# First mixer of a two-block network: another order of the input products, with the recurrence set-up placed between the last ones

## What was changed

The order of the input products becomes keys, queries, values, gate, Fourier input, and the weight stream is reordered to fit. The norms' sums and the rates move beside the value products, the rows and key products of the set-up go between the gate halves and ahead of the Fourier input, whose halves and the channel transform follow them. The decay matrices move from `xn` to `spare`, the attention matrices and decayed queries from a work area to ring buffer 1. So the modulation chunks use two buffers (2 and 0) in turn where they had three, and the first `w_up` chunk (buffer 1) is loaded only after the last output product of the recurrence. The low part of weight chunk 3 goes from VectorE to GpSimd; ScalarE changes its function table more often.

```diff
@@ -96,7 +96,7 @@
-USES = [("ada0", 4), ("kv", 8), ("q", 2), ("z", 2), ("u", 2), ("dft_w", 2), ("vtok", 4), ("ktok", 4), ("ada1", 3), ("dft_b", 4),
+USES = [("ada0", 4), ("kv", 4), ("q", 2), ("v", 4), ("z", 2), ("u", 2), ("dft_w", 2), ("vtok", 4), ("ktok", 4), ("ada1", 3), ("dft_b", 4),
         ("ada1b", 5), ("ada2", 1), ("dft_y", 2), ("ada2b", 7),
@@ -160,7 +160,7 @@
             free[first[f"ada{part}"] + c] = ("dense_full", ada_use(use, part, max(0, 2 * c - 1)) + 1)
-    for c, last in enumerate((4, 8, 10, 12, 14)):
+    for c, last in enumerate((4, 6, 10, 12, 14)):
         free[first["w_in"] + c] = ("dense_full", use["kv"] + last)
@@ -186,7 +186,7 @@
     held_until = {(first["w_out"], 3): ("vn_mm", 1), (first["w_out"] + 1, 0): ("ds_mm", 6),
-                  (first["w_up"], 1): ("vn_mm", 1), (first["w_up"] + 1, 2): ("o_mm", 4),
+                  (first["w_up"], 1): ("o_mm", 4), (first["w_up"] + 1, 2): ("o_mm", 4),
                   (first["w_out"] + 1, LOAD_SLOTS): ("vn_mm", 8)}
@@ -201,7 +201,7 @@
             elif name in ("ada1", "ada2"):
-                r = (c + (1 if name == "ada1" else 2)) % (LOAD_SLOTS - 1)
+                r = (2, 0)[c % 2]
             elif name == "w_out_b":
@@ -221,7 +221,7 @@
     by_dve = [(first[name] + c, half) for name, chunks in (
-        ("w_in", (0, 3, 4)), ("w_out", (1,)), ("w_up", (1,)), ("w_in_a", range(1, 6)), ("w_out_a", range(2)), ("ple0", (1,)),
+        ("w_in", (0, 4)), ("w_out", (1,)), ("w_up", (1,)), ("w_in_a", range(1, 6)), ("w_out_a", range(2)), ("ple0", (1,)),
         ("w_in_b", (1,)), ("w_in_y", range(2)), ("ple1", (1,))) for c in chunks for half in range(2)]
@@ -338,16 +338,15 @@
-    amat = grouped(xn[:].rearrange("p k s t -> p (k s t)"))
+    amat = grouped(spare[:])
     tmat = grouped(ring[LOAD_SLOTS][:])
...
     side = wk("oT").rearrange("p (u h t) -> p u h t", u=4, h=HEADS)
-    p5, p6 = grouped(ring[1][:, 3072:4096]), grouped(ring[2][:, 0:2048])
+    p5, p6 = grouped(blocks), grouped(ring[2][:, 0:2048])
     vnew = ring[2][:, 2048:3072].rearrange("p (d h t) -> p d h t", d=2, h=HEADS)
     kd = ring[0][:, 0:3072].rearrange("p (e h t) -> p e h t", e=6, h=HEADS)
-    attnT = wk("dtmp", 2048).rearrange("p (e h t) -> p e h t", e=4, h=HEADS)
-    qd = wk("dtmp", 2048, 2048).rearrange("p (e h t) -> p e h t", e=4, h=HEADS)
+    attnT, qd = (ring[1][:, 2048 * i:2048 * i + 2048].rearrange("p (e h t) -> p e h t", e=4, h=HEADS) for i in range(2))
     xv = [wk("vc").rearrange("p (u h t) -> p u h t", u=4, h=HEADS), vtok]
@@ -849,9 +848,6 @@
                 key_step(k, (i,))
-        for i in range(4, 8):
-            dense_split(USE["kv"] + i, [(FIRST["w_in"] + i // 4, i % 4)], both)
@@ -866,27 +862,26 @@
-        def four(stage, c):
-            for b in range(2):
-                dense_split(USE[stage] + b, [(FIRST["w_in"] + c, 2 * b + i) for i in range(2)], x_lat)
-                if stage != "q":
-                    for a in {("z", 0): (0, 1), ("z", 1): (2, 3), ("u", 0): (4, 5)}.get((stage, b), ()):
-                        sums_qk(a)
-        four("q", 2)
-        four("z", 3)
-        four("u", 4)
-        w_fourier = arrived(pe, FIRST["fourier"])
+        def latent_half(stage, c, b):
+            dense_split(USE[stage] + b, [(FIRST["w_in"] + c, 2 * b + i) for i in range(2)], x_lat)
+        for b in range(2):
+            latent_half("q", 1, b)
+            if b == 0:
+                sums_qk(0)
+                sums_qk(1)
+        for i in range(4):
+            dense_split(USE["v"] + i, [(FIRST["w_in"] + 2, i)], both)
+            if i < 2:
+                sums_qk(2 * i + 2)
+                sums_qk(2 * i + 3)
...
             at, size = FOURIER[name]
-            return w_fourier[:, at + a:at + a + (n or size)]
-        def token_major(stage, x, readers={}):
+            return ring[SLOT[FIRST["fourier"]]][:, at + a:at + a + (n or size)]
+        def token_major(stage, x):
             for u in range(4):
-                if u in readers:
-                    pe.wait_ge(S[readers[u][0]], readers[u][1])
                 s, half = u // 2, u % 2
@@ -894,19 +889,11 @@
-        for x, name in enumerate(("cos_c", "nsin_c")):
-            dense(USE["dft_w"] + x, [(0, 512, [(fo(name), fo("w_f"))])])
...
-        for n in (USE["u"], USE["u"] + 1):
-            released(pe, n)
-        pe.wait_ge(S["gate_cols"], 1)
-        pe.wait_ge(S["qk_norm"], 6)
@@ -916,7 +903,7 @@
             d, u = e % 2, token_of(e // 2, e % 2)
-            b = bank[(0, 1, 2, 3, 6, 7, 0, 1)[e]]
+            b = bank[row_bank[e]]
             signal(heads(b, lambda h: glog[:, u, 4 * d + h:4 * d + h + 1].to_broadcast([P, P]), lambda h: cums[d]), "g_rows")
@@ -924,40 +911,54 @@
                 pe.wait_ge(S["qd_exp"], e - 3)
-            b = bank[(0, 1, 2, 3, 6, 7, 0, 1)[e]]
+            b = bank[row_bank[e]]
             signal(heads(b, lambda h: beta[:, u, h:h + 1].to_broadcast([P, P]), lambda h: ident), "b_rows")
-        key_products(0, 4)
-        key_products(1, 5)
-        for n in (USE["dft_w"], USE["dft_w"] + 1):
-            released(pe, n)
+        row_bank = (6, 0, 7, 1, 6, 2, 7, 3)
+        pe.wait_ge(S["gate_cols"], 1)
+        pe.wait_ge(S["qk_norm"], 6)
         rates = glog.rearrange("p u c -> p (u c)")
...
         decay_rows(0)
-        for e in (1, 2, 3):
-            decay_rows(e)
+        released(pe, USE["v"] + 2)
+        decay_rows(1)
+        key_products(0, 4)
+        key_products(1, 5)
+        pe.wait_ge(S["gate_cols"], 2)
+        decay_rows(2)
         beta_rows(0)
-        decay_rows(4)
-        pe.wait_ge(S["gate_cols"], 2)
-        decay_rows(5)
+        latent_half("z", 3, 0)
+        released(pe, USE["v"] + 3)
+        decay_rows(3)
         beta_rows(2)
         pe.wait_ge(S["at_ready"], 1)
+        decay_rows(4)
+        latent_half("z", 3, 1)
+        released(pe, USE["z"])
+        decay_rows(5)
+        pe.wait_ge(S["at_ready"], 3)
         decay_rows(6)
-        pe.wait_ge(S["at_ready"], 2)
+        beta_rows(4)
+        released(pe, USE["z"] + 1)
         decay_rows(7)
-        pe.wait_ge(S["at_ready"], 3)
-        key_products(2, 2)
-        beta_rows(4)
         pe.wait_ge(S["at_ready"], 4)
-        key_products(3, 3)
+        key_products(2, 4)
+        key_products(3, 5)
         beta_rows(6)
+        latent_half("u", 4, 0)
+        latent_half("u", 4, 1)
+        arrived(pe, FIRST["fourier"])
+        pe.wait_ge(S["qd_exp"], 4)
+        for x, name in enumerate(("cos_c", "nsin_c")):
+            dense(USE["dft_w"] + x, [(0, 512, [(fo(name), fo("w_f"))])])
+        pe.wait_ge(S["at_ready"], 8)
         query_products(2, 4)
...
-        token_major("vtok", vc, {0: ("at_ready", 7), 1: ("qd_exp", 4), 2: ("at_ready", 8)})
+        token_major("vtok", vc)
         token_major("ktok", kc)
@@ -1574,44 +1575,47 @@
+        def silu(x, use):
+            released(act, use)
+            signal(act.activation(x, x, ACT.Silu), "silu_ready")
+        def root_qk(a):
+            if a >= 2:
+                act.wait_ge(S["qk_norm"], a - 1)
+            root(bank[4 + a % 2][:], bank[6 + a % 2][:], 1.0, "qk_ss", "qk_rstd")
         functions(SILU)
-        for i in range(8):
-            if i == 7:
-                split_next()
-            released(act, USE["kv"] + i)
-            x = (kc if i < 4 else vc)[:, i % 4]
-            signal(act.activation(x, x, ACT.Silu), "silu_ready")
-            if i == 3:
-                split_next()
-        for b in range(2):
-            if b:
-                split_next()
-            released(act, USE["q"] + b)
-            signal(act.activation(qc[:, 2 * b:2 * b + 2], qc[:, 2 * b:2 * b + 2], ACT.Silu), "silu_ready")
+        for i in range(4):
+            silu(kc[:, i], USE["kv"] + i)
+        split_next()
         act.wait_ge(S["ab_dve"], 1)
...
         signal(act.activation(gtmp[1], gtmp[1], ACT.Exp, scale=-1.0), "ab_act")
+        for a in range(2):
+            root_qk(a)
+        functions(SILU)
+        for b in range(2):
+            silu(qc[:, 2 * b:2 * b + 2], USE["q"] + b)
+        split_next()
+        functions(LN_EXP)
+        for a in range(2, 6):
+            root_qk(a)
+        functions(SILU)
+        for i in range(3):
+            silu(vc[:, i], USE["v"] + i)
+        split_next()
+        silu(vc[:, 3], USE["v"] + 3)
+        functions(LN_EXP)
...
-        for a in range(6):
-            if a == 4:
-                to_sbuf("u", 0, wk("oT", 512))
-            if a >= 2:
-                act.wait_ge(S["qk_norm"], a - 1)
-            root(bank[4 + a % 2][:], bank[6 + a % 2][:], 1.0, "qk_ss", "qk_rstd")
-            if a in (0, 1):
-                to_sbuf("z", a, wk("zs", 512, 512 * a))
-        to_sbuf("u", 1, wk("oT", 512, 512))
-        for x in range(2):
-            to_sbuf("dft_w", x, fo_w[:, x])
@@ -1620,15 +1624,21 @@
             d, u = e % 2, token_of(e // 2, e % 2)
+            if e in (3, 5):
+                to_sbuf("z", e // 4, wk("zs", 512, 512 * (e // 4)))
             if e >= 4:
```

(81 more changed lines are left out.)

## The program it belongs to

```python
def mixer_inputs(h, w_in_l, conv_l, a_log_l, dt_bias_l):
    p = h @ w_in_l
    u = p[..., :o1]
    qkv = jax.nn.silu(dwconv1d(p[..., o1:o2], conv_l))
    z = p[..., o2:o3]
    ab = p[..., o3:].astype(jnp.float32).reshape(bsz, length, 4, GDN_HEADS)
    ...

def gated_delta_chunked(q, k, v, beta, g, s0):
    ...
    gc = jnp.cumsum(chunks_s(g), axis=-1)
    diff = gc[..., :, None] - gc[..., None, :]
    decay = jnp.where(lower, jnp.exp(jnp.where(lower, diff, 0.0)), 0.0)
    kb = kc * bc[..., None]
    vb = vc * bc[..., None]
    a_mat = jnp.where(strict, jnp.einsum('nbhid,nbhjd->nbhij', kb, kc) * decay, 0.0)
    t_inv = lax.linalg.triangular_solve(eye + a_mat, ...)      # unit lower triangle
    attn_intra = jnp.where(lower, jnp.einsum('nbhid,nbhjd->nbhij', qc, kc) * decay, 0.0)
    ...
```

## The kernel as it stood

| | |
|---|---|
| median of three runs | 1645.48 us (1642.63 to 1648.1) |
| profiled execution, own time | 1639.81 us |
| its span | 1638.0 us |
| TensorE matmul busy | 1342.8 us (82%) |
| VectorE, ScalarE, GpSimd busy | 582.6, 429.3, 215.1 us |
| chain that ended last | PE 55%, DMA 37%, DVE 5%, ACT 2% |

### Profiler output for the unedited kernel

How to read it: one execution, slowest core, us unless ns; L and a number is a source line. 1 busy time by engine, 2 the same in 40 slices (tenths; PEclk the granted TensorE clock), 3 DMA queues, 4 the chain that set the end, 5 groups by cost and what they waited for, 6 DMA issues and landing times.

```text
span 1638.0 us, 21896 instructions
## 1 busy us (share of the span) xinstructions
PE 1342.8 (82%) x9532; PEld 886.7 (54%) x9532; DVE 582.6 (36%) x1152; ACT 429.3 (26%) x645; POOL 215.1 (13%) x115
## 2 busy tenths in 40 slices
PE   6999999999999997677676668999977666675678
PEld 3797798999999943122122114999722211221227
DVE  4567655887167411011011013686201101100116
ACT  3354346444354210000000012484200000000005
POOL 0407223876410000000000000000000000000000
PEclk9999899999999898788788788999978878878889
DMA  9324353454647899999999999458899999999992
GB/s 400 144 111 168 158 219 131 179 190 138 214 157 278 327 417 426 427 427 427 429 427 427 427 427 411 186 201 343 341 427 427 427 427 427 427 427 426 429 408 99
DMA packets 52625, 528.44 MB, mean 323 GB/s; under 512 B 4784, under 2 KB 4912, under 8 KB 20144
## 3 DMA queue, kind: packets, MB, share of 16 engines
q1 hardware_dynamic: 51952, 525.22, 78.3%
q10 hardware_dynamic: 576, 1.79, 0.3%
HBM read 525.94 MB, written 1.05 MB: 322 GB/s over the span
## 4 chain that ended last, share of the span: by engine, by line
PE 55%; DMA 37%; DVE 5%; ACT 2%; issue 1%; SPq 1%; POOL 1%; DVEq 0%; ACTq 0%; POOLq 0%
PE bank L669 25%; DMA ring<-in_w_gate 11%; PE bank L1279 10%; DMA work<-in_w_down 8%; DMA ring<-in_w_up 8%; DMA work<-in_w_up 6%; PE bank L1299 5%; DMA ring<-in_w_down 4%; PE bank L1361 3%; PE bank L1429 2%; PE bank L662 2%; PE bank L902 1%; PE bank L741 1%; PE bank L1158 1%; DVE ring L2374 1%
## 5 line engine op out<-in xcount | busy, mean ns | idle before, releaser
L1279 PE MATMUL bank<-ring,work 128*32 128x512 f32 x1232 | 321.8, 739 | 143.6 <-DMA ring<-in_w_up 73.2
L669 PE MATMUL bank<-work_rounded,ring_rounded 128*128 128x256 f32 (+1 forms) x2000 | 304.7, 288 | 2.2 <-DVE work_rounded L2067 1.2
L669 PEld LDWEIGHTS bank<-work_rounded,ring_rounded 128*128 128x128 f32 x2000 | 267.9, 190 | 9.5 <-issue 2.9
L669 PE MATMUL bank<-xn_rounded,ring_rounded 128*128 128x256 f32 (+1 forms) x1472 | 248.3, 284 | 1.2 <-DVE xn_rounded L2101 1.2
L1279 PEld LDWEIGHTS bank<-ring,work 128*32 128x32 f32 x1232 | 69.9, 131 | 308.2 <-issue 109.1
L669 PEld LDWEIGHTS bank<-xn_rounded,ring_rounded 128*128 128x128 f32 x1472 | 202.6, 188 | 5.7 <-issue 2.7
L2684 DVE TENSOR_TENSOR work<-work,bank 128x512 f32<-128x512 f32 x16 | 11.0, 687 | 546.6 <-PE bank L1279 546.6
L1966 POOL TENSOR_TENSOR ring_rounded<-ring,ring_rounded 128x2048 fp32r<-128x2048 f32 (+1 forms) x37 | 158.0, 4288 | 174.7 <-ACT ring_rounded L1502 174.7
L1279 PE MATMUL bank<-work 128*32 128x512 f32 x496 | 153.0, 661 | 32.9 <-DMA work<-in_w_gate 19.1
L2035 POOL TENSOR_TENSOR work<-work_rounded,work 128x128 f32<-128x128 f32 x32 | 12.1, 399 | 1060.9 <-PE bank L1336 727.9
L1502 ACT ACTIVATE ring_rounded<-ring 128x2048 fp32r<-128x2048 f32 (+1 forms) x76 | 133.0, 1795 | 54.0 <-PE bank L669 33.7
(11 more groups left out here) (337 smaller groups left out, 1725.3 us busy)
## 6 DMA issues: line engine op xcount, KB each, us to landing
ring<-in_dense SPq DMA_DIRECT2D x47, 2048.0 KB, 8.8
ring<-in_w_up SPq DMA_DIRECT2D x38, 2048.0 KB, 30.1
ring<-in_w_gate SPq DMA_DIRECT2D x36, 2048.0 KB, 29.6
ring<-in_w_down SPq DMA_DIRECT2D x34, 2048.0 KB, 29.7
work<-in_w_gate SPq DMA_DIRECT2D x16, 2048.0 KB, 23.8
work<-in_w_down SPq DMA_DIRECT2D x16, 2048.0 KB, 32.1
spare<-in_w_gate SPq DMA_DIRECT2D x8, 2048.0 KB, 29.2
work<-in_w_up SPq DMA_DIRECT2D x8, 2048.0 KB, 32.9
```

The source lines that it names most:

```text
L669: last = mm(out, rv(high_store[r][:, at:at + P]), rv(x[part][k]), start=opens and k == 0 and j == 0, stop=closes and k == n_k - 1 and j == 2)
L1279: ins = mm(out[slots(y), :], xg[:, k, slots(y)], expert_columns(w, at, 512), start=k == 0, stop=k == KT - 1)
```

## Measured

The edit cost 1.0% of the run time.

The changed kernel takes 1661.54 us (median of four runs, 1660.95 to 1663.41) against 1645.55 us of the kernel before (1642.63 to 1648.1): a ratio of 1.0103, 95% interval 1.0078 to 1.0127. It is slower by 16 us, outside the forecast range (1637 to 1651 us), where no change was forecast.

A forecast was written before the change was run, and what follows sets the result against it. Modulation loads and their rows were to bound the join: 18 us gained in the set-up, 9 kept at the solve, minus 1 to 2 at the join, up to 2 back; 1645 us, 80% range 1637 to 1651, no change that counts.

The forecast's parts named there:

- the set-up: Masks, decays, key products before the solve, started after the value products: eighth matrix ready near 131 us, 16 to 18 sooner.
- The gain at the solve: Inversion of the blocks: modulation column near 148 us, so the solve starts about 9 us sooner, over near 179, not 185.7.
- two buffers: Modulation products before the join: six chunks late instead of five, last load after Fourier products, join about 187 against 185.7 us.
- The other side: Before the recurrence: TensorE idles and gets a lower clock there, 1649 us; slower by over 0.3% had chance 0.22.

## Looking back

### Why the prediction was wrong

**The main cause.** The change costs 22.5 us at the join of the inverted blocks, TensorE's first work on them (185.7 to 208.2 us), by two things that it brought along. GpSimd's subtraction of the gate's weight chunk blocks VectorE, and TensorE waits behind it; and the loads of the modulation weights stand in series, because they have two buffers where they had three. The first modulation rows begin 12.1 us later (162.5 against 150.5), and from them to the join it takes 45.6 us against 35.2. With the GpSimd work held back, these rows began 11.4 us sooner and the join 9.9, and the kernel was 0.5% slower than before instead of 1.0%. With the last six of the eight modulation loads cut to one eighth, the join began 13.0 us sooner, 11.9 of it behind the first rows. With both, it began at 184.8 us, 23.3 sooner, so the two costs add. (The two kernels with cut loads are compared only up to the output projection: later they enter a branch that the others never run.) A join at 184.8 us is 0.8 ahead of the kernel before, but this kernel also lacks a load wait that the one before has, and its first modulation rows are 0.7 us later (151.15). Read so, the new order itself gained nothing.

**The step that was missing: GpSimd beside VectorE.** The prediction put at nothing, without a word on it, that the low part of the gate's weight chunk goes from VectorE to GpSimd. In the changed kernel GpSimd subtracts two tiles in SBUF, in two halves from 84.67 us on for 9.10 us. In that time two logarithm steps on a 128x32 tile, otherwise 0.19 us each, lasted 4.64 and 4.43 us. They ended at 89.37 and 93.82 us, the halves at 89.30 and 93.77. VectorE runs in order: the squares for the fifth and sixth norm came at 97.5 us, and TensorE waited 8.36 us for them. It then began at half its clock (0.50 granted from 98.3 to 102.0 us), so four norm sums took 3.78 us and not 1.9. One wait on GpSimd, with the same work done later beside convolutions that read PSUM, gave back 11.4 us at the first modulation rows and 9.9 at the join; the rest went to load waits that grew from 10.0 to 10.4 us and to row products at a lower clock (3.27 us twice instead of 1.92). By the Trainium skill, page SBUF — State Buffer, section Who interferes with whom, a VectorE instruction with two SBUF inputs contends with a GpSimd instruction that reads SBUF, the shared ports are an exclusive lock, and a VectorE instruction with at most one SBUF input does not contend outside the two-port modes. The trace agrees: 4.6 us against 0.19 for steps with two SBUF inputs, and 0.75 us beside GpSimd as without it for convolutions with one operand from PSUM.

**The term that was mis-sized: the set-up.** The prediction took the set-up from 125.4 to 149.0 us for a chain of the vector engines with TensorE waiting, and counted on 16 to 18 us. The busy time by stage of the kernel before said otherwise: TensorE was busy for 21.11 of these 23.60 us. A group of eight matmuls of 128 columns takes about 0.9 us, as ten such groups in the kernel before show:

```profile
129.35 9.18 PE L902 MATMUL bank<-consts,work 128*128 128x128 f32 x80
```

Moved between gate and Fourier products, this work pushes them back by its own length. With both costs taken away the transposes of the blocks, which open the solve, began 10.6 us sooner, not 16 to 18, and the last latent product ended later, at 144.2 us instead of 125.4. With the costs in place the transposes began at 149.7 us, 0.7 later than before.

**The gain at the solve.** The prediction did see that the solve waits for a modulation column, and put that at 148 us, 9 us sooner. It came at 167.4 in the changed kernel, and at 156.0 with both costs away, 1.2 sooner than before, because all the work ahead of it on TensorE is the same in another order: its rows begin at 151.15 us against 150.45. So the forecast gain became a wait of 9.4 us of VectorE.

**The step that held in part: two buffers.** The prediction had the load of a chunk start when the rows two chunks back are done, the last load wait for the Fourier products and the join follow it. This sequence is what the trace shows, 20 us later than drawn, and its length was right: from the first chunk of the second modulation part to the join 23 us were drawn (164 to 187) and 24.2 measured (183.97 to 208.17; 18.8 before). The three load waits up to that chunk, 6.2 us together, have no term of their own in the sum. And the whole was set off against a solve that begins 9 us sooner, which did not happen, and so came out as a loss of 1 to 2 us. In the old order two buffers alone moved the join by 14.1 us and the time by 0.9%.

**The other side.** The prediction's slow case was 1649 us by a lower clock. The clock did fall, though not after every wait: a row product of 1.92 us took 2.95 behind the last load (0.63 granted), and 1.92 behind the three loads before it. It was a small part of two causes that were larger.

### What to carry to other kernels

Before work is moved "into the shade" of an engine, read whether that engine was idle in the stretch it leaves: with TensorE busy for 21 of 24 us, another order of the same products brought nothing here. Give buffers that a reorder takes from a weight stream their full price, a load with its latency and the rows behind it in series. And when work goes to GpSimd, look at what VectorE does in that very stretch: here the instructions with two SBUF inputs stopped and those with an operand from PSUM did not, and a later start of the GpSimd work was enough to take TensorE's wait away.

### What the runs showed of the hardware

- A blocked VectorE instruction counts as busy in the profile: it shows as a long duration (4.64 us for a 128x32 step of 0.19 us), not as idle time with a releaser. VectorE's busy time from 86.0 to 103.3 us is 16.42 us and looks like work.
- The same happened earlier beside the subtraction for the values' chunk. That subtraction kept its place, but the new order puts squares of keys beside it where convolutions stood: two squares of 0.69 us took 6.57 us together from 72.7 us on. With only the later subtraction held back they still took 6.58, and TensorE waited for nothing of VectorE's. In the changed kernel they made VectorE some 5 us late for the logarithm steps, which began at 84.5 us, just as GpSimd began its next subtraction at 84.7. Whether removing this first block alone would have avoided the second was not tested.
- Row products behind a load wait came at both clocks. Four of them, behind waits of 3.30, 3.82, 4.12 and 4.21 us, took 3.26, 2.95, 3.46 and 3.27 us instead of 1.92; one behind 2.65 us took 3.27, another behind 2.61 us took 1.92, and the six behind 1.7 to 2.0 us took 1.92.
